# Silu of the convolution moved into layer 1's projections, Fourier and convolution rows rounded ahead of one out-projection unit, and one product placed ahead of the gate rows

## The edit

Three things are moved; no arithmetic is changed. (1) In both layers the product `cu 0` is made ahead of `gi` and `gf`. (2) In layer 1 the Silu of the convolution is applied behind the eighth v product, three products after the one with the variance, and no longer after the Fourier copies. (3) In both layers the split of one more unit (`wout 2`; `SPL` is 3, and the units before it are already split) is placed behind the rounding of the y2 tiles on ScalarE (there also behind the warming of Exp) and on VectorE.

```diff
--- before.py
+++ after.py
@@ -439,7 +439,7 @@
 
         def proj_outputs(layer):
             tbs = range(NTB) if layer == 0 else range(LTB, NTB)
-            units = [("g", 0), ("f", 0), ("f", 1), ("gi", 0), ("gf", 0), ("cu", 0), ("cu", 1), ("cg", 0), ("cg", 1)]
+            units = [("g", 0), ("f", 0), ("f", 1), ("cu", 0), ("gi", 0), ("gf", 0), ("cu", 1), ("cg", 0), ("cg", 1)]
             units += [("q", h) for h in range(MH)] + [("k", h) for h in range(MH)]
             units += [("v", (half, b)) for half in range(2) for b in range(NTB)]
             units += [("o", (half, b)) for half in range(2) for b in tbs]
@@ -1167,6 +1167,14 @@
                         if p == 0 and k == 4:
                             high_to(place["mlp", 0, 0] + 2)
 
+            def conv_silu(layer):
+                lo, hi = cols(layer, False)
+                for ct in range(2):
+                    sc.wait_ge(cnorm_ready[layer], ct + 1)
+                    w = layer * 2 + ct
+                    act_fn(acc2[:, ct, lo:hi], acc2[:, ct, lo:hi], ACT.Silu, bias=vec[:, V_CB + w:V_CB + w + 1],
+                           scale=vec[:, V_CG + w:V_CG + w + 1]).then_inc(csil_ready[layer], 1)
+
             def mixer(layer):
                 lo, hi = cols(layer, False)
                 for n, (kind, i) in enumerate(outputs_of[layer]):
@@ -1207,6 +1215,8 @@
                         for ct in range(2):
                             sc.wait_ge(cvar_mm[layer], ct + 1)
                             act_fn(csq[:, ct, lo:hi], bank[5 + ct][:, lo:hi], ACT.Sqrt, bias=eps).then_inc(croot_ready[layer], 1)
+                    if layer and n == variance_at(layer) + 3:
+                        conv_silu(layer)
                     if kind == "gf":
 
                         sc.wait_ge(nabs_ready[layer], 1)
@@ -1228,12 +1238,8 @@
                         sc.wait_ge(fab_mm[layer], n)
                         act_fn(fab[:, 2 * s:2 * s + 2, ct, :], fab_bank(layer, s, ct)[:, :].rearrange("p (b f) -> p b f", b=2),
                                ACT.Copy).then_inc(fab_ready[layer], 1)
-                for ct in range(2):
-                    sc.wait_ge(cnorm_ready[layer], ct + 1)
-                    w = layer * 2 + ct
-                    act_fn(acc2[:, ct, lo:hi], acc2[:, ct, lo:hi], ACT.Silu, bias=vec[:, V_CB + w:V_CB + w + 1],
-                           scale=vec[:, V_CG + w:V_CG + w + 1]).then_inc(csil_ready[layer], 1)
-                high_to(place["wout", layer, 0] + SPL)
+                if layer == 0:
+                    conv_silu(layer)
                 for ct in range(2):
                     sc.wait_ge(csil_ready[layer], ct + 1)
                     act_fn(y2[0][:, 2 + ct, lo:hi], acc2[:, ct, lo:hi], ACT.Copy).then_inc(csil_ready[layer], 1)
@@ -1242,6 +1248,7 @@
                     act_fn(y2[0][:, ct, lo:hi], bank[2 + ct][:, lo:hi], ACT.Copy).then_inc(fyh_ready[layer], 1)
 
                 warm(ACT.Exp)
+                high_to(place["wout", layer, 0] + SPL)
                 sc.wait_ge(gate_cols[layer], 2)
                 sc.wait_ge(fy_mm[layer], 2)
 
@@ -1590,7 +1597,6 @@
             def mixer_low(layer):
 
                 lo, hi = cols(layer, False)
-                low_to(place["wout", layer, 0] + SPL)
                 for ct in range(2):
                     dve.wait_ge(csil_ready[layer], 2 + ct + 1)
                     V.tensor_tensor(y2[1][:, 2 + ct, lo:hi], acc2[:, ct, lo:hi], f(y2[0][:, 2 + ct, lo:hi]),
@@ -1599,6 +1605,7 @@
                     dve.wait_ge(fyh_ready[layer], ct + 1)
                     V.tensor_tensor(y2[1][:, ct, lo:hi], bank[2 + ct][:, lo:hi], f(y2[0][:, ct, lo:hi]),
                                     ALU.subtract).then_inc(ycat_ready[layer], 1)
+                low_to(place["wout", layer, 0] + SPL)
 
             def heads(layer):
                 tbs = list(range(NTB)) if layer == 0 else list(range(LTB, NTB))
```

## What the kernel has to compute

```python
h = modulate(rmsnorm(x, norm1_g), shift, scale)
p = h @ w_in                      # q, k, v, o, gates g, Fourier part f, convolution parts cu, cg
y_mlstm = bidirectional_mlstm(p)  # 4 heads x 128, gates from g: scans along the tokens
y_f = real(fft over positions and channels of f)
a = p_cu * sigmoid(p_cg)
y_c = silu(group_norm(depthwise_conv31(a)))
x = x + gate * (concat([y_mlstm, y_f, y_c]) @ w_out)
```

## Baseline

| | |
|---|---|
| Time, median of 3 runs (lowest to highest) | 1761.47 us (1758.51 to 1762.0) |
| Profiled execution: its own time, its span | 1761.38 us, 1759.6 us |
| TensorE busy | 1689.4 us (96%) |
| VectorE busy | 1156.5 us (66%) |
| ScalarE busy | 913.1 us (52%) |
| Share of TensorE in the chain that ended last | 91% |
| Splitting one unit, high half (ScalarE, L1100), mean | 1882 ns |
| Splitting one unit, low half (VectorE, L1437), mean | 2257 ns |

### Profiler output for the unedited kernel

One profiled execution on the slowest core, in us unless ns is written; L12 is line 12 of the kernel. 1 busy time (PEld: TensorE's weight loads), 2 busy tenths in 40 slices (PEclk: granted clock), 3 DMA queues, 4 the chain that ended last, 5 costly groups with the idle time before them and its releaser, 6 DMA issues.

```text
span 1759.6 us, 22285 instructions
## 1 busy us (share of the span) xinstructions
PE 1689.4 (96%) x8509; PEld 1363.5 (77%) x8509; DVE 1156.5 (66%) x1282; ACT 913.1 (52%) x892; POOL 0.2 (0%) x4
## 2 busy tenths in 40 slices
PE   5999999999999998898989999999999999999997
PEld 2788658988888886786687888888888888888885
DVE  3684455622223334864557888897989889798986
ACT  3523532422222222634337676776867777676765
POOL 0000000000000000000000000000000000000000
PEclk8899999999999999898979999999999999999998
DMA  9526483222322232333927989797999989797993
GB/s 353 158 81 215 153 306 112 88 90 91 95 96 96 84 96 72 97 120 123 355 72 245 336 306 390 283 384 289 388 337 336 380 294 387 286 385 294 381 365 111
DMA packets 214017, 401.66 MB, mean 228 GB/s; under 512 B 8096, under 2 KB 80072, under 8 KB 213960
## 3 DMA queue, kind: packets, MB, share of 16 engines
q1 hardware_dynamic: 213520, 400.71, 63.9%
q10 hardware_dynamic: 440, 0.15, 0.0%
HBM read 399.78 MB, written 1.05 MB: 228 GB/s over the span
## 4 chain that ended last, share of the span: by engine, by line
PE 91%; DVE 3%; ACT 2%; DMA 2%; issue 1%; ACTq 0%; DVEq 0%
PE bank L989 19%; PE bank L580 12%; PE bank L581 12%; PE bank L582 12%; PE bank L993 9%; PE bank L1036 9%; PE bank L1042 4%; PE bank L945 2%; PE bank L605 2%; PE bank L734 2%; PE bank L717 1%; PE bank L963 1%; PE bank L951 1%; DMA raw<-in_w_in_dram 1%; DVE wL L1437 1%
## 5 line engine op out<-in xcount | busy, mean ns | idle before, releaser
L1889 DVE TENSOR_TENSOR wL<-raw,wH 128x2048 fp32r<-128x2048 f32 x264 | 598.2, 2288 | 89.6 <-ACT wH L1368 89.6
L1368 ACT ACTIVATE wH<-raw 128x2048 fp32r<-128x2048 f32 x264 | 504.4, 1918 | 153.8 <-PE bank L993 82.8
L989 PE MATMUL bank<-wH,hTeH 128*128 128x512 f32 x704 | 282.2, 401 | 2.7 <-DVE hTeL L1895 2.7
L989 PE MATMUL bank<-wH,hTeL 128*128 128x512 f32 x704 | 278.9, 396 | 0.0
L1437 DVE TENSOR_TENSOR wL<-raw,wH 128x2048 fp32r<-128x2048 f32 (+1 forms) x67 | 151.1, 2257 | 193.2 <-ACT wH L1100 193.2
L580 PE MATMUL bank<-hH,wH 128*128 128x512 f32 (+1 forms) x624 | 234.1, 375 | 15.9 <-DVE wL L1437 8.9
L581 PE MATMUL bank<-hL,wH 128*128 128x512 f32 (+1 forms) x624 | 232.8, 373 | 0.0
L582 PE MATMUL bank<-hH,wL 128*128 128x512 f32 (+1 forms) x624 | 232.6, 373 | 0.0
L1100 ACT ACTIVATE wH<-raw 128x2048 fp32r<-128x2048 f32 (+1 forms) x67 | 126.1, 1882 | 139.8 <-PE bank L582 127.8
L993 PE MATMUL bank<-wL,hTeH 128*128 128x512 f32 x704 | 193.6, 396 | 0.0
L989 PEld LDWEIGHTS bank<-wH,hTeH 128*128 128x128 f32 x704 | 132.7, 188 | 32.8 <-issue 2.9
(11 more groups left out here) (247 smaller groups left out, 2208.7 us busy)
## 6 DMA issues: line engine op xcount, KB each, us to landing
raw<-in_moe_w_gate_up_dram SPq DMA_DIRECT2D x162, 1024.0 KB
raw<-in_moe_w_down_dram SPq DMA_DIRECT2D x88, 1024.0 KB
raw<-in_w_mod_dram SPq DMA_DIRECT2D x48, 1024.0 KB
raw<-in_w_in_dram SPq DMA_DIRECT2D x22, 1024.0 KB
raw<-in_ffn_w_gate_up_dram SPq DMA_DIRECT2D x44, 512.0 KB
raw<-in_moe_w_gate_up_dram SPq DMA_DIRECT2D x32, 512.0 KB
raw<-in_ffn_w_down_dram SPq DMA_DIRECT2D x11, 1024.0 KB
raw<-in_w_out_dram SPq DMA_DIRECT2D x8, 1024.0 KB
```

Source lines behind the costliest of these rows:

```text
L989: mm(o, hTe[m][:, k, :], w[:, i, :], start=k == 0 and m == 0, stop=False)
L1368: act_fn(wH[:, half, :], raw[:, n % RAW, :], ACT.Copy).then_inc(high_ready, 1)
L1889: V.tensor_tensor(wL[:, half, :], raw[:, n % RAW, :], f(wH[:, half, :]), ALU.subtract).then_inc(unit_ready, 1)
```

## Forecast, written ahead of the run

The prediction took TensorE to bound the kernel nearly throughout, so the change acts only on its few gaps, which end at ScalarE and VectorE chains. Sum: +2.8 +1.9 -0.7 -3.1 +0.8 = +1.7 us, so 1763.2 us; range 1759.3 to 1766.8.

## On the chip

The kernel needs nearly the same time, 0.18% more.

| | before | changed |
|---|---|---|
| Time, median of 20 runs each (lowest to highest) | 1761.34 us (1758.51 to 1763.27) | 1764.25 us (1762.91 to 1765.99) |
| Profiled execution: its own time, its span | 1761.38 us, 1759.6 us | 1764.32 us, 1762.5 us |

The ratio is 1.0018, with a 95% interval of 1.0011 to 1.0025: the changed kernel is slower by 2.9 us by the medians, 1.9 to 4.4 us by the interval.

What follows compares the result with a forecast made beforehand.

Steps and rivals of the forecast that it cites:

- The gate chain holds up q: Layer 1, first q product: cu 0 ahead delays the gf copy and with it q by about 2.8 us.
- The half clock behind the longer gap: Layer 1, ahead of q: TensorE's idle time grows from 2.95 to some 7 us; half clock behind it costs about 1.9 us.
- The gain ahead of the heads of layer 1: After layer 1's Fourier products: with Silu and one unit's split moved, the scores start near 817.2, 3.1 us gained.
- The moved split in layer 1 ends when the first dm comes due anyway: Layer 1 heads: the split moved behind ends near 822.1, when the first dm comes due anyway; no loss counted.
- The moved split holds up dm in layer 0: Layer 0 heads: the unit's low half ends near 211.3 and holds up dm, which started at 210.50; 0.8 us lost.
- A faster clock in layer 0 by cu 0 behind the gap: Layer 0: cu 0 directly behind the gap may avoid the slow clock, worth 0 to 1.4 us, say 0.7.
- The loads of w_mod restart about 8 us later in layer 0 but land in time: Layer 0: w_mod loads restart about 8 us later but land just in time; no cost counted.
- The way to the other side: Strongest faster case: full clock behind both gaps, gf copy only 2 us later, about 1757.8 us; 0.10 for over 0.2% faster.

## Review

### Why the prediction was right, and where single steps missed

The forecast was a loss of 1.7 us over the 1761.47 us known then, so 1763.2 us, within a range of 1759.3 to 1766.8 us. The changed kernel took 1764.25 us against 1761.34 us, a loss of 2.9 us with a ratio of 1.0018; the forecast put 0.66 on a difference within 0.2%, and the interval of 1.0011 to 1.0025 reaches past that. The sum was of small terms of both signs, and that it came this near is in part luck: the terms that it left out or took too small went both ways, and in the heads of layer 1 two of 2.3 us each cancelled.

The main cause is the new order in layer 1, with the first convolution product (cu 0) ahead of the two small products that make the gate rows (gi and gf). With this order alone made in the kernel before, it took 1764.86 us against 1761.44 us; with this order alone taken out of the changed kernel it took 1758.38 us, 5.9 us less.

- **The gate chain holds up q: right, 3.0 us for 2.8.** The serial chain on ScalarE and VectorE starts with ScalarE's copy of gf, and VectorE makes the low half that q waits for only behind it. ScalarE copied gf 7.70 us instead of 4.71 us after it copied g, and the first q product started 3.0 us later (23.56 for 20.56 us). TensorE was through with its other products 1.3 us sooner (16.3 us after the copy of g, for 17.6), so its gap grew from 2.9 to 7.3 us.
- **The half clock behind the longer gap: right, 2.4 to 2.5 us for 1.9.** The granted clock was 1.00 (2.4 GHz) up to 736 us, 0.59 from there to 741 us while TensorE stood idle, and 0.50 (1.2 GHz) in the next 5 us; q took 2.4 us longer. With the gap filled by products that nobody reads, q started as late but ran at 1.00, its copy came 2.5 us sooner and the kernel took 1761.43 us. The Trainium skill says in "TensorE: Matmul & The Clock Gate" ("What's actually happening") that the clock has these two levels and is at the lower one when the engine has been idle; this trace agrees, with 0.50 behind 7.3 us of idleness.
- **The gain ahead of the heads of layer 1: right in size, 3.2 us for 3.1, but half wrong in its reason.** The gap between the Fourier products and the first scores shrank from 4.19 to 0.98 us. The step put this down to "Silu with its table and one unit's split" standing ahead of the rounding. With Silu put back there and the split left behind it, the gap was still 0.98 us: Silu, its table load and the first roundings fit beside the Fourier products that the last copy waits for. The split was what stood in the way.
- **The moved split in layer 1 ends when the first dm comes due anyway: wrong, it holds dm up by some 2.3 us.** dm takes the first row maximum, which follows the scores. The step kept the pace of the kernel before, where the scores ran at a clock of 0.50 behind the gap of 4.19 us and took 3.75 us. Behind the gap of 0.98 us they took 1.97 us, and the first row maximum was ready 2.6 instead of 4.9 us after the start of the scores. The moved low half ended 5.1 us after it, and dm began 5.0 us after it as before. So a gain of 2.3 us by the clock, which the sum left out, and this loss cancelled, and only the 3.2 us were left. This is read from one trace of each kernel; the three other kernels with the moved split show the same 5.0 us, and none was run with the split elsewhere.
- **A term that was left out: Silu within the projections delays an o product.** ScalarE loads the table of Silu (1.28 us), runs it, splits a unit and loads the table of Sigmoid again (1.28 us), and a product of o waits 0.7 us for its bank. From the copy of q to the last copy of o the stretch grew from 67.88 to 69.06 us; with Silu put back it was 67.87 us. The first dm then came 1.3 us sooner after the copy of g, but the time of 1764.05 us is not told apart from 1764.25 us.
- **The moved split holds up dm in layer 0: right, 0.75 us for 0.8.** The last copy of the Fourier rows into y2 still waited for the last Fourier product, so nothing was gained, and dm started 4.73 instead of 3.98 us after the scores.
- **A faster clock in layer 0 by cu 0 behind the gap, 0 to 1.4 us: not shown to come from the change.** From the copy of g to the last copy of o, layer 0 took 128.98 us in the profile before and 127.72 us in the one of the changed kernel, which fits the term. But with layer 0 untouched and only layer 1 reordered it took 127.44 us, with a clock of 1.00 where the profile before has 0.57. So the slow stretch can be absent with layer 0's order as before. All four traces with cu 0 ahead there show 1.00 and 127.6 to 127.8 us, so that the order makes this surer is not excluded either.
- **The loads of w_mod restart about 8 us later in layer 0 but land in time: right.** Counted from the first scores they started 7.6 us later (203.72 us against scores at 206.52, then 209.99 against 205.15), and none of the waits of TensorE in layer 0's heads is for a load.
- **The way to the other side, 1757.8 us: wrong in its sum.** With a full clock and a delay of only 2 us the forecast's own terms give +2.0 -0.7 -3.1 +0.8 = -1.0 us, so 1760.5 us, or 1759.8 us with all of the 1.4 us in layer 0. The forecast itself doesn't rest on it.

The terms as read from one trace of each kernel: +3.0 and +2.4 at q, +1.2 at o, -3.2 ahead of the scores, -2.3 and +2.3 behind them, +0.75 in layer 0, together +4.2 us, less the 0 to 1.3 us of layer 0's clock: 2.9 to 4.2 us, where the interval is 1.9 to 4.4 us. The forecast missed 1.2 us by leaving out the wait at o and 0.7 us by two terms taken too small; its 0.7 us credit in layer 0 can't be checked.

### What to carry to other kernels

Moving work ahead of a short product, so that it runs where the engine was slow, is worth nothing when this short product starts the chain that the next real wait ends on. Trace that wait back first: here TensorE was through with the products ahead of q 1.3 us sooner, and q started 3.0 us later and ran at half clock. Of several instructions that stand ahead of a rounding, only those count that end later than what the rounding also waits for: here the unit's split did and Silu with its table load did not. When a gap shrinks, ask whether the work behind it then runs at full clock, and count from that what comes due next: here the moved split, placed by the old pace, became the new limit. A function that is moved between uses of another one brings that other's table load with it.

### What the runs showed of the hardware

Whether a gap of TensorE costs only itself or also a slow clock differed from place to place. In layer 1 a gap of 2.13 us with the two small gate products behind it was followed by a clock of 0.50; with the full product cu 0 behind it the clock stayed at 1.00. The gap of 2.95 us ahead of q kept 1.00, and one of 7.29 us at the same place did not. Ahead of the scores a gap of 4.19 us was followed by 0.50, and behind one of 0.98 us the scores took 1.97 instead of 3.75 us. In layer 0, behind a gap of 1.6 to 1.7 us, the same order of products showed 0.57 in one execution and 1.00 in another, in the windows of the kernel before and of the kernel with only layer 1 reordered:

```profile
68.00:70.00 2.00, 2.00 (x5) 1.08 (x4) 1.13 (x2) 1.51 (x3) 0.00 (x0) 0.57 0.30 30
```

```profile
68.00:70.00 2.00, 2.00 (x10) 1.64 (x9) 0.68 (x1) 1.97 (x3) 0.00 (x0) 1.00 0.65 150
```

So a microsecond seen in a single profile before and after a change need not be the change's.

A change of ScalarE's table cost 1.28 us of load and little more: the instruction before it ended at 804.07, the load for Silu started at 804.09 and Silu at 805.39. The Trainium skill, in "ScalarE: Activation LUTs" ("What ACT_TABLE_LOAD costs"), gives 1283 ns for the load, which this trace confirms, and adds a drain of about 1380 ns to each change of set; in these rows there is no room for it, and the measurement decides.
